# RWKV scan: the scaling of two factors by the decays' exponential moves from VectorE to GpSimd, and the rounding of the GLA output behind it

## The chip, the cores and the metric

The kernel runs on one core of a Trainium2 chip. The time is the device time of one execution in microseconds, and the figure that counts is the median over runs. The engines are TensorE (PE in the profile; PEld is its weight load), VectorE (DVE), ScalarE (ACT), GpSimd (POOL) and SyncE (SP), which here issues the DMAs. Each engine works through its own instructions in order and waits on semaphores that the others raise.

## The reference, cut to what matters

The reference is one layer of a diffusion backbone: an input projection of 256 latent and 256 context tokens, two recurrent mixers in parallel (RWKV-7 and GLA), a gated merge with an output projection, and a SwiGLU feed-forward part. The change touches the RWKV scan. It runs in both directions over the tokens, for 16 heads of dimension 64, and at each token does

```python
sa = jnp.einsum('bhvk,bhk->bhv', s, kk_t)
s = (s * w_t[:, :, None, :] - sa[..., None] * (kk_t * a_t)[:, :, None, :]
     + v_t[..., None] * k_t[:, :, None, :])
```

and, for latent tokens, multiplies the state `s` by `r`. `w_t` is the decay of each channel. The latent tokens start from the state that the context tokens left, for each direction. The GLA mixer gives a second tensor of 1024 values for each latent token, which the merge multiplies by a weight after the scan.

## The kernel before, in words

The kernel is a chain of stages, with a barrier of all engines between them: inputs, the input projection, GLA, the preparation of RWKV, the RWKV scan, the merge with both projections into the feed-forward part, and its down projection. The scan is the function `phase_rwkv_scan`.

It works by chunks of 64 tokens: 512 tokens are 8 chunks, the first 4 of them context and the last 4 latent, and each is done for both directions, forward (`_f`) and backward (`_b`). These 16 half chunks are taken alternately, f, b, f, b. Within a chunk the recurrence becomes small products of 64x64 tiles, 16 for the 16 heads, and the inverse of a triangular matrix that is grown in five levels.

For each half chunk, VectorE first sums the decays' logarithms along the chunk (`prepare`, L1425, tile `b`). ScalarE turns the sum into two exponentials: `es` (L1530, with a minus sign) and `e2` (L1535; the profile calls it `e`). The tile `ldr` holds, in this order, the logarithms of the decays and two factors of the update, each 128 x 512. `prepare1` (L1431) multiplies both factors by `es`, in place, in one VectorE instruction of 128 x 1024. `prepare2` (L1439) and `prepare3` (L1447) multiply two other tiles by `e2` into the query tile `q12` (`q` in the profile). TensorE makes the scores from `q12` and the scaled `ldr` (L1608, L1619, L1625), and VectorE masks them (L1466, L1472, L1477). TensorE also transposes both scaled factors (L1631).

Growth of the inverse: TensorE multiplies (`grow`, L1657), VectorE transposes the result (L1450) and masks it into `step` (L1452, both inputs in SBUF), and TensorE multiplies by it again. After five levels come `close`, `inverse` (L1498), and on TensorE the right side (L1677 and L1679), `u` (L1686), for latent chunks the output (L1698 to L1702), and the state's update (L1714, L1716). VectorE adds the update to the state (L1506) and multiplies the state by its last decay (L1509).

Which of these follow each other is written out by hand in `run`, once for all engines: every engine walks through the same list of names and does those that it has. At one place of the list, `now` is the half chunk being prepared, `lev` the one before, whose inverse grows, and `last` the one before that, whose state is updated. `prepare1(now)` stands between the growth stages 1 and 2 of `lev`. `prepare(ahead)` stands at the end of the list during the context chunks, and behind growth stage 3 in the latent ones.

GpSimd clears the state at the start. Then it waits for the GLA output, which SP loads in chunk 2 (`gla_in`), and splits it into a rounded part and the rest: a cast (L1583) and a subtraction (L1585), each of 128 x 2048, into `yb`. The merge stage is the first to read `yb`. SP loads the next chunk's `ldr` once the scan of the decays, the first query product and the second transposition of the chunk before are done (L1386).

Of the kernel before, what the change touches and what calls it, by code (L numbers as in the profile page):

```python
# [20 lines left out]
P = 128  # L21
# [5 lines left out]
C = 64  # L27
# [10 lines left out]
ALU = mybir.AluOpType  # L38
# [42 lines left out]
def b32(ap):  # L81
    return ap.bitcast(f32)
# [1149 lines left out]
def phase_rwkv_scan(nc, A, out, env, y_sum, yb, raw):  # L1232
# [3 lines left out]
    U8 = PAIRS  # L1236
# [3 lines left out]
    def sm(name, d):  # L1240

        if (name, d) not in names:
            names[name, d] = sem(f"s_{name}_{'fb'[d]}")
        return names[name, d]

    with ExitStack() as st:
# [5 lines left out]
        def pair_of(name, shape, dt=f32):  # L1252
            return [alloc(st, f"{name}_{x}", [P] + shape, dt) for x in "fb"]
# [3 lines left out]
        ldr = pair_of("ldr", [3, U8, C])  # L1257
        b = pair_of("b", [U8, C])
        e2 = pair_of("e2", [U8, C + 1])
        es = pair_of("es", [U8, C])  # L1260
# [28 lines left out]
        def quads(t):  # L1289
            return t.rearrange("p (b u) c -> p b u c", b=2)  # L1290
# [7 lines left out]
        def narrow(p, part=0):  # L1298
            at = part * (BANK // 2)
            return p[:].rearrange("p (b x) -> p b x", b=2)[:, :, at:at + BANK // 2].rearrange("p b (u c) -> p b u c", c=C)  # L1300
# [23 lines left out]
        def latent(c):  # L1324
            return c >= CTX // C
# [10 lines left out]
        def run(step):  # L1336

            def go(name, at, *which):
                if at and name in step:
                    step[name](*at, *which)  # L1340
            go("prepare", HALVES[0])
            for n in range(len(HALVES) + 2):
                d = n % 2
                now = HALVES[n] if n < len(HALVES) else None
                last = HALVES[n - 2] if n >= 2 else None
                lev = HALVES[n - 1] if 1 <= n <= len(HALVES) else None
                ahead = HALVES[n + 1] if n + 1 < len(HALVES) else None
                early = now and latent(now[0]) and last
                go("grow", lev, 0)
                go("stage", lev, 1)  # L1350
                go("rhs", last)
                go("prepare1", now)
                go("grow", lev, 1)
                go("stage", lev, 2)
                go("u", last)
                go("prepare2", now)
                go("grow", lev, 2)
                go("stage", lev, 3)
                if early:
                    go("prepare", ahead)  # L1360
                go("output", last)
                go("prepare3", now)
                go("state", last)
                go("ends", now)
                go("grow", lev, 3)
                go("stage", lev, 4)
                go("scores1", now)
                go("scores2", now)
                go("grow", lev, 4)
                go("close", lev)  # L1370
                go("open", now)
                go("tokens", now)
                go("flips", now)
                if not early:
                    go("prepare", ahead)
                go("inverse", lev)

        with nc.Block() as block:

            @block.sync  # L1380
            def _(sp):
                for c, d in HALVES:
                    at = c * C if d == 0 else (LAST + 4 - c if latent(c) else LAST - 4 - c) * C
                    if c:
                        for n in ("q1", "b", "s2tr"):
                            sp.wait_ge(sm(n, d), c)  # L1386
                    sp.dma_start(ldr[d][:].rearrange("p a u t -> p (a u) t"), dir_d[d, :, :, at:at + C])\
                      .then_inc(sm("in", d), 16)
                    sp.dma_start(kkv[d][:].rearrange("p a u t -> p (a u) t"), shared_d[:, :, at:at + C])\
                      .then_inc(sm("in_kkv", d), 16)  # L1390
                    if c == 0 and d == 0:
                        sp.dma_start(masks[:], A["scan_masks"]).then_inc(sm("masks", 0), 16)
                    if c == 2 and d == 0:
                        sp.dma_start(g[:], yb_d).then_inc(sm("gla_in", 0), 16)
                        raw.prefetch(sp, *first_merge(A))
                    if latent(c):
                        if not first_latent(c):
                            sp.wait_ge(sm("q2", d), c - 4)
                        rat = at_token(c, d)
                        sp.dma_start(rc[d][:], r_d[:, :, rat:rat + C]).then_inc(sm("rin", d), 16)  # L1400

            @block.vector
            def _(dve):
# [22 lines left out]
                                           data1=ldr[d][:, 0].rearrange("p u c -> p (u c)")[:, rev], initial=0.0,  # L1426
                                           op0=ALU.mult, op1=ALU.add).then_inc(sm("b", d), 1)

                def prepare1(c, d):
                    dve.wait_ge(sm("es", d), c + 1)  # L1430
                    dve.tensor_tensor(ldr[d][:, 1:3], ldr[d][:, 1:3], es[d][:].unsqueeze(1).broadcast_to([P, 2, U8, C]),  # L1431
                                      ALU.mult).then_inc(sm("s12", d), 1)

                def prepare2(c, d):
                    dve.wait_ge(sm("in_kkv", d), c * 16 + 16)
                    dve.wait_ge(sm("e2", d), c + 1)
                    if c:
                        dve.wait_ge(sm("rhs", d), c)
                    dve.tensor_tensor(q12[d][:, :, 0, :], kkv[d][:, 0], decays(d, 1), ALU.mult).then_inc(sm("q1", d), 1)  # L1439
# [72 lines left out]
                def output(c, d):  # L1512
                    if not adds(c):
# [2 lines left out]
                    dve.wait_ge(sm("y", d), c - 3)  # L1516
                    dve.wait_ge(sm("ycopy", 1 - d), 2)
                    dve.tensor_tensor(quads(yat), quads(yat), narrow(pb[d]), ALU.add).then_inc(sm("ysum", d), 1)
                run(dict(prepare=prepare, prepare1=prepare1, prepare2=prepare2, prepare3=prepare3, stage=stage, scores1=scores1, scores2=scores2,
                         close=close, open=open_, inverse=inverse, state=state, output=output))  # L1520

            @block.scalar
# [55 lines left out]
            @block.gpsimd  # L1578
            def _(pool):
                for t in S:  # L1580
                    pool.memset(t[:], 0.0).then_inc(sm("cleared", 0), 1)
                pool.wait_ge(sm("gla_in", 0), 16)
                pool.tensor_copy(yb[:, 0], g[:]).then_inc(sm("gla_hi", 0), 1)  # L1583
                pool.wait_ge(sm("gla_hi", 0), 1)
                pool.tensor_tensor(yb[:, 1], g[:], b32(yb[:, 0]), ALU.subtract).then_inc(sm("gla_lo", 0), 1)  # L1585
                pool.wait_ge(sm("gla_lo", 0), 1)
# [1282 lines left out]
```

## Time and profile before

| | |
|---|---|
| median of 3 runs | 2313.04 us |
| single runs | 2306.59, 2313.04, 8365.78 us |
| profiled execution | 2315.64 us |
| its span from first to last instruction | 2313.9 us |
| mean granted TensorE clock | 0.956 of full speed |
| TensorE busy | 2130.2 us, 92% |
| VectorE busy | 1365.2 us, 59% |
| ScalarE busy | 792.7 us, 34% |
| GpSimd busy | 277.5 us, 12% |

The run of 8365.78 us lies far from the others. The shares are means over stages that differ, so the scan has to be read from its own stretch, which the rows below give in us from the start of the span. In a row of the timeline the first figure is the start, the second the duration; in brackets stands how long the engine was idle ahead of the instruction, and who ended that. A wait that is ended by "issue" is one in which the profile shows nothing that the engine waited for.

### The profile page before, as it was taken

Reading aid. Unit: us, or ns where it says so; the run is one execution under the profiler, and the core shown is the slowest. Engines: PE = TensorE matmul, PEld = TensorE weight load, DVE = VectorE, ACT = ScalarE, POOL = GpSimd, SP = SyncE. Lnnn points to the kernel's source line nnn. Section 1 sums busy time; section 2 is a strip of 40 time slices with the busy share of each in tenths; the row PEclk is TensorE's granted clock in tenths of the full one; section 3 lists DMA queues with packets and bytes.
Section 4 is the critical chain, followed back from the end, with each engine's and each line's share of the span. In section 5 each row is a group of like instructions: output and inputs, shape, how many; then the busy total and the mean of one; then the engine's idle time right before and its main releaser. Section 6 shows DMA issues by size and latency. Waiting matters only on the chain. (4 is left out here: it accounts for less than half of the span.)

```text
span 2313.9 us, 41375 instructions
## 1 busy us (share of the span) xinstructions
PE 2130.2 (92%) x18131; PEld 1787.9 (77%) x18131; DVE 1365.2 (59%) x1287; ACT 792.7 (34%) x858; POOL 277.5 (12%) x135
## 2 busy tenths in 40 slices
PE   7679999999899879958889899989999999989997
PEld 3268888888589767758888878868888888868886
DVE  3465666666249437657876658555656566554444
ACT  1232112112252225423433346444343343433332
POOL 0232222223114024301000011000000000000000
PEclk9679999999799989979999999989999999999999
DMA  9979888884544369766342167745565565555552
GB/s 327 349 261 322 326 311 297 314 294 136 165 119 107 87 176 320 254 145 162 81 85 58 31 141 251 285 145 164 182 196 185 186 194 181 194 224 208 191 200 73
DMA packets 406449, 458.53 MB, mean 198 GB/s; under 512 B 107582, under 2 KB 356782, under 8 KB 388766
## 3 DMA queue, kind: packets, MB, share of 16 engines
q1 hardware_dynamic: 398688, 445.24, 60.3%
q10 hardware_dynamic: 7614, 11.10, 1.3%
q8 instruction: 120, 1.97, 0.4%
q14 instruction: 27, 0.22, 0.0%
HBM read 415.98 MB, written 40.32 MB: 197 GB/s over the span
## 5 line engine op out<-in xcount | busy, mean ns | idle before, releaser
L271 PE MATMUL pf<-h,f_w_hi 128*128 128x512 f32 x1320 | 463.9, 395 | 0.0
L270 PE MATMUL pf<-h,f_w_lo 128*128 128x256 f32 x1320 | 367.5, 278 | 0.3 <-DVE h L2503 0.3
L216 DVE TENSOR_TENSOR f_w_lo<-t_w_raw,f_w_hi 128x2048 fp32r<-128x2048 f32 x88 | 201.4, 2289 | 169.3 <-ACT f_w_hi L210 169.3
L271 PEld LDWEIGHTS pf<-h,f_w_hi 128*128 128x128 f32 x1320 | 247.7, 188 | 54.1
L210 ACT ACTIVATE f_w_hi<-t_w_raw 128x2048 fp32r<-128x2048 f32 x88 | 168.9, 1919 | 292.3 <-PE pf L271 283.6
L270 PEld LDWEIGHTS pf<-h,f_w_lo 128*128 128x128 f32 x1320 | 248.3, 188 | 4.6 <-DVE h L2503 0.6
L210 ACT ACTIVATE p_w_hi<-h_w_raw 128x2048 fp32r<-128x2048 f32 (+1 forms) x52 | 96.4, 1901 | 340.7 <-DVE stage L727 252.2
L210 ACT ACTIVATE h<-t_w_raw 128x2048 fp32r<-128x2048 f32 x76 | 144.6, 1912 | 192.9 <-PE d_out L2759 134.3
L262 PE MATMUL p_in<-h,p_w_lo 128*128 128x512 f32 (+1 forms) x512 | 199.3, 389 | 0.0
L260 PE MATMUL p_in<-h,p_w_hi 128*128 128x512 f32 (+1 forms) x512 | 199.3, 389 | 0.0
L261 PE MATMUL p_in<-h,p_w_hi 128*128 128x512 f32 (+1 forms) x512 | 199.3, 389 | 0.0
L2759 PE MATMUL d_out<-h,hid 128*128 128x512 f32 x704 | 176.5, 392 | 10.4 <-DVE d_w_lo L216 10.4
L859 DVE SCALAR_TENSOR_TENSOR late_acc<-h_of_x,siluc,late_acc 128x2048 f32<-128x2048 f32 x60 | 160.4, 2674 | 38.5 <-DMA h_of_x<-in_ada_w 36.8
L216 DVE TENSOR_TENSOR d_w_lo<-t_w_raw,h 128x2048 fp32r<-128x2048 f32 x44 | 100.6, 2291 | 128.2 <-ACT h L210 128.2
L2759 PEld LDWEIGHTS d_out<-h,hid 128*128 128x128 f32 x704 | 133.1, 189 | 38.5 <-DVE d_w_lo L216 10.7
L216 POOL TENSOR_TENSOR p_w_lo<-h_w_raw,p_w_hi 128x2048 fp32r<-128x2048 f32 (+1 forms) x26 | 123.5, 4750 | 314.4 <-ACT p_w_hi L210 314.4
L904 PE MATMUL r_pg<-h_of_x,gate_w 128*128 128x256 f32 x512 | 117.7, 389 | 18.2 <-PEq L101 11.9
L904 PEld LDWEIGHTS r_pg<-h_of_x,gate_w 128*128 128x128 f32 x512 | 99.8, 196 | 40.3 <-issue 26.6
L904 PE MATMUL po<-h_of_x,gate_w 128*128 128x256 f32 x512 | 118.3, 388 | 2.2 <-ACT g_vt L1868 0.9
L904 PEld LDWEIGHTS po<-h_of_x,gate_w 128*128 128x128 f32 x512 | 98.3, 196 | 17.5 <-issue 2.2
L261 PEld LDWEIGHTS p_in<-h,p_w_hi 128*128 128x128 f32 (+1 forms) x512 | 95.7, 187 | 20.6
L262 PEld LDWEIGHTS p_in<-h,p_w_lo 128*128 128x128 f32 (+1 forms) x512 | 95.7, 187 | 20.4
(415 smaller groups left out, 3804.6 us busy)
## 6 DMA issues: line engine op xcount, KB each, us to landing
h_of_x<-in_ada_w SPq DMA_DIRECT2D x64, 1024.0 KB, 5.1
h_w_raw<-in_w_in SPq DMA_DIRECT2D x51, 1024.0 KB, 7.4
t_w_raw<-in_ffn_w_gate SPq DMA_DIRECT2D x44, 1024.0 KB, 5.1
t_w_raw<-in_ffn_w_up SPq DMA_DIRECT2D x44, 1024.0 KB, 5.1
t_w_raw<-in_ffn_w_down SPq DMA_DIRECT2D x44, 1024.0 KB, 4.8
h_w_raw<-in_ada_w SPq DMA_DIRECT2D x32, 1024.0 KB, 8.8
gate_w<-in_w_in SPq DMA_DIRECT2D x32, 1024.0 KB, 5.9
t_w_raw<-in_w_out SPq DMA_DIRECT2D x16, 1024.0 KB, 6.0
```

The costliest lines, as they stand in the source:

```text
L210: act.activation(self.hi[:, m % self.S, 0:w], self.raw[:, s, 0:w], ACT.Copy)\
L216: eng.tensor_tensor(self.lo[:, m % self.S, 0:w], self.raw[:, s, 0:w], b32(self.hi[:, m % self.S, 0:w]), ALU.subtract)\
L260: pe.matmul(o, wh, xh, start=first, stop=False)
L261: pe.matmul(o, wh, xl, start=False, stop=False)
L262: return pe.matmul(o, wl, xh, start=False, stop=last)
L270: pe.matmul(hi, wl, x[:, 0, k, :], start=False, stop=False)
L271: return pe.matmul(both, wh, x[:, :, k, :], start=False, stop=last)
L859: dve.scalar_tensor_tensor(out=acc, in0=self.raw[:, t % 2], scalar=scalar, in1=acc, op0=ALU.mult, op1=ALU.add).then_inc(self.used, 1)
L904: mm = pe.matmul(self.banks[t % nb][:, 0:SEQ], self.raw[:, t % 2, k * P:(k + 1) * P], self.hx[:, k, :], start=k == 0, stop=k == KT - 1)
L2759: return pe.matmul(po[4 * b + c][:], hid[:, part, t, b * P:(b + 1) * P], v[:, s, 512 * c:512 * c + 512], start=first, stop=stop)
```

## The change

`prepare1` is taken from VectorE's list and given to GpSimd, with the same operands and the same wait on `es`. GpSimd walks through `run` with that one name, so it does the 16 multiplies in the order of the half chunks, each when its `es` is ready. The cast and the subtraction of the GLA output, unchanged, now follow the sixteenth multiply. Nothing else is edited: what waits for the scaled factors waits on the same semaphore (`s12`).

```diff
@@ VectorE
-                def prepare1(c, d):
-                    dve.wait_ge(sm("es", d), c + 1)
-                    dve.tensor_tensor(ldr[d][:, 1:3], ldr[d][:, 1:3], es[d][:].unsqueeze(1).broadcast_to([P, 2, U8, C]),
-                                      ALU.mult).then_inc(sm("s12", d), 1)
-
...
-                run(dict(prepare=prepare, prepare1=prepare1, prepare2=prepare2, prepare3=prepare3, stage=stage, scores1=scores1, scores2=scores2,
+                run(dict(prepare=prepare, prepare2=prepare2, prepare3=prepare3, stage=stage, scores1=scores1, scores2=scores2,
                          close=close, open=open_, inverse=inverse, state=state, output=output))
@@ GpSimd
                 for t in S:
                     pool.memset(t[:], 0.0).then_inc(sm("cleared", 0), 1)
+
+                def prepare1(c, d):
+                    pool.wait_ge(sm("es", d), c + 1)
+                    pool.tensor_tensor(ldr[d][:, 1:3], ldr[d][:, 1:3], es[d][:].unsqueeze(1).broadcast_to([P, 2, U8, C]),
+                                       ALU.mult).then_inc(sm("s12", d), 1)
+                run(dict(prepare1=prepare1))
                 pool.wait_ge(sm("gla_in", 0), 16)
                 pool.tensor_copy(yb[:, 0], g[:]).then_inc(sm("gla_hi", 0), 1)
```

## Rows read from the trace of the kernel before

**Rows 1.** Busy time by stretch: from:to, length, engines, PEclk, DMA share, GB/s

```profile
1050.00:1070.00 20.00, 15.26 (x404) 14.72 (x406) 12.77 (x16) 5.98 (x11) 6.57 (x2) 0.83 0.93 287
1100.00:1320.00 220.00, 200.17 (x6272) 195.34 (x6268) 161.77 (x228) 80.29 (x140) 0.00 (x0) 0.99 0.34 67
```

**Rows 2.** Timeline of VectorE around one multiply: start, duration, engine, line, instruction, idle before

```profile
1047.12 0.69 DVE L1452 TENSOR_TENSOR step_f<-turned_f,masks 128x512 f32<-128x512 f32 x1
1047.73 1.22 DVE L1431 TENSOR_TENSOR ldr_b<-ldr_b,es_b 128x1024 f32<-128x1024 f32 x1
1049.17 0.72 DVE L1450 STREAM_TRANSPOSE turned_f<-pb 128x512 f32<-128x512 f32 x1 [0.22 <-PE pb L1657]
```

**Rows 3.** Timeline of ScalarE and TensorE in the same stretch

```profile
1045.80 0.72 ACT L1530 ACTIVATE es_b<-b_b,refs 128x512 f32<-128x512 f32 x1 [0.78 <-DVE b_b L1425]
...
1047.93 1.13 PE L1657 MATMUL pb<-grown_f,step_f 64*64 64x64 f32 x32
```

**Rows 4.** GpSimd's multiply in the GLA stage: count, duration ns min/median/max

```profile
L1834 POOL TENSOR_TENSOR K<-k,E x16: 2345/2364/3402, 684.0 to 759.5; 128x1024 f32<-128x1024 f32 x16
```

**Rows 5.** Timeline around the rounding of the GLA output

```profile
1056.06 2.05 POOL L1583 CAST yb<-b_gla 128x2048 fp32r<-128x2048 f32 x1 [63.45 <-DMA b_gla<-gla_y_scratch]
1058.19 4.53 POOL L1585 TENSOR_TENSOR yb<-b_gla,yb 128x2048 fp32r<-128x2048 f32 x1
...
1059.78 0.72 DVE L1450 STREAM_TRANSPOSE turned_f<-pb 128x512 f32<-128x512 f32 x1 [3.42 <-PE pb L1657]
1060.53 2.74 DVE L1452 TENSOR_TENSOR step_f<-turned_f,masks 128x512 f32<-128x512 f32 x1
...
1063.32 0.86 PE L1657 MATMUL pa<-grown_f,step_f 64*64 64x64 f32 x14 [0.24 <-DVE step_f L1452]
```

**Rows 6.** Timeline of GpSimd and VectorE in the GLA stage

```profile
703.33 5.93 POOL L1834 TENSOR_TENSOR K<-k,E 128x1024 f32<-128x1024 f32 x2 [4.31 <-ACT E L1888]
703.64 3.39 DVE L1986 TENSOR_TENSOR Q<-q,E 128x1024 f32<-128x1024 f32 x1
706.96 1.35 DVE L1974 COPY_PREDICATED ez<-gm,pl 128x512 f32<-128x512 uint32 x2
```

**Rows 7.** Waits from 1010 to 1146: us in total, times, longest

```profile
PE pb L1657 <- issue: 6.5, 7, 2.9
...
PE pa L1686 <- issue: 4.4, 2, 2.5
```

**Rows 8.** Timeline of SP's queue and of TensorE around one such halt

```profile
1044.48 0.52 SPq L1387 DMA_DIRECT2D ldr_f<-rwkv_dir_scratch  x1
...
1051.14 0.97 PE L1686 MATMUL pa<-rhs_b,xt_b 64*64 64x64 f32 x25 [1.82 <-issue]
```

**Rows 9.** Timeline of ScalarE and VectorE in three latent half chunks

```profile
1169.44 0.72 ACT L1530 ACTIVATE es_f<-b_f,refs 128x512 f32<-128x512 f32 x1 [1.26 <-DVE b_f L1425]
...
1171.05 0.69 DVE L1509 TENSOR_TENSOR S_b<-S_b,e_end_b 128x512 f32<-128x512 f32 x1
...
1191.11 0.72 ACT L1530 ACTIVATE es_b<-b_b,refs 128x512 f32<-128x512 f32 x1 [1.26 <-DVE b_b L1425]
...
1192.16 0.69 DVE L1447 TENSOR_TENSOR q_f<-rc_f,e_f 128x512 f32<-128x512 f32 x1 [1.09 <-PE pb L1702]
...
1193.95 0.69 DVE L1506 TENSOR_TENSOR S_f<-S_f,pa 128x512 f32<-128x512 f32 x1 [1.10 <-PE pa L1716]
...
1258.82 0.72 ACT L1530 ACTIVATE es_f<-b_f,refs 128x512 f32<-128x512 f32 x1 [1.26 <-DVE b_f L1425]
...
1262.18 0.69 DVE L1506 TENSOR_TENSOR S_b<-S_b,pa 128x512 f32<-128x512 f32 x1 [1.10 <-PE pa L1716]
```

**Rows 10.** Timeline around the last half chunk's exponential

```profile
1281.36 0.72 ACT L1530 ACTIVATE es_b<-b_b,refs 128x512 f32<-128x512 f32 x1 [1.26 <-DVE b_b L1425]
...
1286.70 0.69 DVE L1452 TENSOR_TENSOR step_b<-turned_b,masks 128x512 f32<-128x512 f32 x1
...
1288.47 1.09 PE L1625 MATMUL pb<-q_f,ldr_f 64*64 64x64 f32 x31
```

## The prediction

> **What bounds the kernel now.** Read the stretches first. The scan runs from about 998 to 1342 us; in its steady part TensorE is busy 200.17 of 220 us and VectorE 161.77 [rows 1]. So neither engine's total is the limit alone: the scan is one chain that goes from TensorE to VectorE and back, sixteen times over (a half chunk is one chunk of one direction), and what counts is which wait ends last at each link.
>
> Read next VectorE in order of time around one moved multiply [rows 2]. The reader is to see three things: the growth step (L1452) ends at 1047.81; the multiply by the exponentials (L1431) follows at once, for 1.22 us; and the transposition behind it still has to wait 0.22 us for TensorE's growth product (L1657). That product began at 1047.93 [rows 3], 0.12 us after the growth step, not after the multiply. The multiply thus lies entirely beside TensorE's product, and the chain passes through the growth step. The multiply's input, the exponential on ScalarE, begins at 1045.80 and takes 0.72 us [rows 3], so it is ready at 1046.52, in front of the growth step and not behind it.
>
> **What leaves VectorE: nothing gained.** Sixteen multiplies of 1.22 us, 19.5 us of busy time, go. Their cover is TensorE's growth product, 1.13 us [rows 3]; without them VectorE waits about 1.4 us there instead of 0.22. Only if that product ended earlier would any of the 19.5 be gained.
>
> **What GpSimd pays.** Its multiply of the same size (128x1024, two inputs in SBUF) takes 2.36 us in the median, at most 3.40 [rows 4]. I take 2.36, as nothing else is queued there. The result is wanted by the scores (L1608), in the written order four growth stages later, so the multiply's own length is hidden, except in the first half chunk, where nothing covers it: 2.36 - 1.22 = 1.1 us.
>
> **What it does to VectorE.** While GpSimd rounded the GLA output, a growth step asked for at 1060.53 took 2.74 us instead of 0.69: it ended at 1063.27, 0.55 after GpSimd's subtraction (1058.19 + 4.53 = 1062.72) [rows 5]. A transposition begun at 1059.78, inside the same subtraction, kept its 0.72. In the GLA stage a VectorE multiply of two SBUF tiles took 3.39 us beside a GpSimd multiply, and the predicated copies right behind it, one input from PSUM, 0.68 each beside the next one [rows 6]; that VectorE multiply got in between the two of GpSimd that take 5.93 together. So: VectorE instructions with both inputs in SBUF stand still for the whole of a GpSimd multiply, the others don't, and the waiter goes next. The growth step, the scaling of the state by its last decay (L1509) and the second query product (L1447) have both inputs in SBUF; the rows show the wait on the first alone, and I give it to all three.
>
> The Trainium skill says the same more widely (SBUF — State Buffer, Who interferes with whom): any VectorE instruction with two SBUF inputs contends with a GpSimd instruction that reads SBUF. The rows agree for the growth step and the GLA multiply, which waited, and for the transposition and the copies, which did not; no row shows it for L1509 or L1447. Taken narrowly, for the growth step alone, the rows would drop term B below and make the sum 14.0 instead of 18.9.
>
> **Term A, context half chunks and the first latent one.** Here the scan of the decays closes a step, so the exponential comes just ahead of the growth step. GpSimd starts some 0.08 us after its release (1056.06 + 2.05 to 1058.19 [rows 5]), so it holds from 1046.60 to 1048.96 and the growth step ends at 1048.96 + 0.55 = 1049.51 instead of 1047.81: 1.70 us late, and TensorE's next product with it. Eight half chunks of this pattern give 13.6, with the first one's 1.1 in all 14.7.
>
> Part comes back. TensorE's stream also halts with nothing to wait for, mostly in the growth product or the product behind it: 6.5 and 4.4 us in this stretch [rows 7]. One such halt ends at 1051.14, 6.7 us after the queue issued the next chunk's loads at 1044.48 [rows 8]. If its end hangs on those transfers and not on TensorE's progress, the new wait lies inside it. The ends are 0 and 10.9 back. I take half, 5.5, since the longest halts (2.9 and 2.5) exceed the 1.70 that they could hide and some lie elsewhere in the step. A = 14.7 - 5.5 = 9.2.
>
> **Term B, the next six half chunks (latent, all but the last).** The decays' scan is early here, and GpSimd's multiply falls on the state update. Twice it hits the state's scaling: exponential at 1169.44, GpSimd until 1172.60, scaling ends 1173.15 instead of 1171.74, 1.4 late [rows 9]. Four times it hits the second query product, behind which the state's addition is queued. Of these the first: GpSimd until 1191.11 + 3.16 = 1194.27, query product until 1194.82, addition at about 1194.8 instead of 1193.95, 0.8 late; the last, by the same sum from 1258.82, 0.3 late at 1262.18. Their mean, 0.5, four times, and 1.4 twice: B = 4.9. It is carried on by the growth step and the score copy queued behind. Ends: 0 (TensorE's scores cover it) and 6.0 (0.8 four times).
>
> **Term C, the rounding.** It follows the last multiply. From 1281.36 [rows 10]: multiply until 1284.5; one waiting query product (0.55); cast 2.05, until about 1287.2; the state's scaling, 0.55; subtraction 4.53, until about 1292.3. The growth step due at 1286.70 then ends at 1292.8 instead of 1287.39, 5.4 late. The score product that needs the copy behind it began at 1288.47, 1.08 after that step; less some 0.7 for the copy, a slack of 0.4. So 5.0. Where it stood before, only 0.24 us reached TensorE [rows 5], which is saved: C = 4.8. Ends: 0, if both fall into gaps, and 6.0, without the slack and with the subtraction ahead of the scaling (5.4 + 0.55). The rounded tensor itself is wanted only in the next stage.
>
> No transfer is added; SP's loads wait, as before, for the decays' scan, the first query product and the last transposition of the chunk before, and move with them. GpSimd's queue holds only the sixteen multiplies and the rounding, and ScalarE's next exponential of the same direction comes a whole chunk later.
>
> **Sum.** 9.2 + 4.9 + 4.8 = 18.9 us, against the profiled execution's 2315.64: 2334.5. That execution lies 2.6 above the median, 2313.04; on the median the forecast is **2332**. By the ends of the terms: 3.8 + 0 + 0 = 4 to 14.7 + 6.0 + 6.0 = 27, so 2317 to 2340. About 2% (46 us) is what a measurement here can tell from no change.
>
> **Rivals.**
> *VectorE released.* Place: the transposition behind each multiply. If it were VectorE's queue that makes the chain late, taking 1.22 us out of each half chunk would give up to 19.5 us: 2294. It decides where the growth product has ended before the multiply would have. For it: VectorE is the second fullest engine [rows 1]. Against it: the 0.22 us wait behind the multiply [rows 2]. Chance 0.09.
> The Trainium skill (Perfetto Trace Analysis, Optimizing Scalar/DVE Operations) holds that handing work to another engine may pay where VectorE is saturated, and warns that GpSimd shares a read port with it; at 161.77 of 220 us the trace shows it unsaturated.
>
> *Hidden anyway.* TensorE's halts swallow the whole of A, and TensorE's scores B; the rounding falls into gaps. Then 0 to 4 us: about 2315. For it: the halts' 10.9 us. Against: they are nine, and two of them alone hold 5.4 [rows 7]. Chance 0.15.
>
> *GpSimd loses the race.* In A its multiply asks about 0.5 us before the growth step (1046.60 against 1047.12). If it came later, VectorE would go first, GpSimd would hold until 1047.81 + 2.4 = 1050.2 and hit the next growth step, asked for at about 1049.9 (1049.17 + 0.72): it would end at 1050.75 instead of 1050.6, 0.15 late. A would be 1.2 + 1.1 = 2.3, the sum 12.0: 2325. Chance 0.10.
>
> *TensorE's clock.* In the 20 us from 1050, 4.7 of them idle on TensorE, its granted clock was 0.83 of full speed (2.4 GHz); in the steady part it was 0.99 [rows 1]. If the new waits brought the first value everywhere, 200 us of products would grow by 0.99/0.83, about 38 us, on top of 18.9: 2370, slower by over 2%. It decides if waits of 1.7 us, a half chunk apart, do what a halt of 2.9 [rows 7] and its neighbours did there; against it, they add at most 1.7 us of idle time to a half chunk. Chance 0.04.
>
> The change does what it says in any case: each multiply waits for its own exponential alone.
>
> **How the numbers follow.** Forecast (4 to 27 us) 0.62; released 0.09; hidden 0.15; race lost 0.10; clock 0.04. The range leaves out the released case and the clock, takes in the hidden one with the spread of a few us between runs, and the terms' upper ends with 5 to spare: 2310 to 2345. By the bound of 2%, the forecast and the three rivals below it are all within: same 0.94, slower 0.05, faster 0.01.
>
> **What would show it.** Sixteen GpSimd multiplies near 2.4 us from the exponentials on; eight growth steps of VectorE at about 2.4 us instead of 0.69, and waits of TensorE's growth product for them near 1.6; two state scalings near 2.1; after the last multiply a growth step near 4.5. The transposition that followed the multiply waits for TensorE longer than 0.22. The forecast is wrong if the growth steps stay at 0.69 (no block), or if they are long and the scan (998 to 1342) is as short as before: then the halts took everything.

## The result, and the profile after

The changed kernel takes 2328.5 us in the median (2326.99 to 2333.0) against 2311.69: ratio 1.0085, 95% interval 1.007 to 1.010, or 16 to 23 us slower. The ratio leaves out the execution of 8365.78 us, which lifts the median of the kernel before; so it gives 19.6 us where the medians lie 16.8 apart. The forecast was 2332, 18.9 us over the median of 2313.04. The two profiled executions are only 11.35 us apart (2326.99 and 2315.64), as the one before lies 4 us above its median and the one after 1.5 below; so terms are read from both traces, and sums from timed runs.

The first line of the profile's page, busy time by engine, has the trade at once: VectorE has lost sixteen multiplies, yet is busy for longer than before (1365.2 us), because instructions that stand still count as busy.

```profile
PE 2127.8 (92%) x18131; PEld 1784.6 (77%) x18131; DVE 1370.9 (59%) x1271; ACT 792.4 (34%) x858; POOL 316.1 (14%) x151
```

The timeline of the changed kernel at the place of [rows 2, 3] shows the block:

```profile
1051.19 0.72 ACT L1525 ACTIVATE es_b<-b_b,refs 128x512 f32<-128x512 f32 x1 [0.78 <-DVE b_b L1425]
...
1051.99 2.36 POOL L1580 TENSOR_TENSOR ldr_b<-ldr_b,es_b 128x1024 f32<-128x1024 f32 x1 [15.42 <-ACT es_b L1525]
...
1052.51 2.39 DVE L1447 TENSOR_TENSOR step_f<-turned_f,masks 128x512 f32<-128x512 f32 x1
...
1054.96 1.15 PE L1658 MATMUL pb<-grown_f,step_f 64*64 64x64 f32 x32 [1.45 <-DVE step_f L1447]
1056.22 0.72 DVE L1445 STREAM_TRANSPOSE turned_f<-pb 128x512 f32<-128x512 f32 x1 [1.32 <-PE pb L1658]
```

GpSimd starts 0.08 after the exponential and takes 2.36. The growth step asks at 1052.51 and ends at 1054.90, 0.55 after GpSimd; TensorE waits 1.45 for it. The transposition behind waits 1.32 where it waited 0.22: the freed time of VectorE is idle time. Seven growth steps look like this one (1.98 to 2.39 us). Eight were forecast; the timeline shows what became of the other:

```profile
1071.08 2.34 POOL L1580 TENSOR_TENSOR ldr_f<-ldr_f,es_f 128x1024 f32<-128x1024 f32 x1 [16.72 <-ACT es_f L1525]
...
1073.56 1.08 PE L1658 MATMUL pa<-first_b,step_b 64*64 64x64 f32 x29 [2.76 <-issue]
...
1075.50 0.69 DVE L1447 TENSOR_TENSOR step_b<-turned_b,masks 128x512 f32<-128x512 f32 x1
```

TensorE halted there for 2.76 us, so the growth step was asked for 2.08 us after GpSimd had finished, and kept its 0.69: this block was hidden in a halt.

In the latent half chunks, the same timeline at the places of [rows 9]:

```profile
1156.07 2.52 DVE L1504 TENSOR_TENSOR S_f<-S_f,e_end_f 128x512 f32<-128x512 f32 x1
...
1199.65 0.69 DVE L1442 TENSOR_TENSOR q_f<-rc_f,e_f 128x512 f32<-128x512 f32 x1 [0.22 <-PE pb L1703]
...
1200.26 2.38 POOL L1580 TENSOR_TENSOR ldr_b<-ldr_b,es_b 128x1024 f32<-128x1024 f32 x1 [19.89 <-ACT es_b L1525]
...
1202.16 1.02 DVE L1504 TENSOR_TENSOR S_f<-S_f,e_end_f 128x512 f32<-128x512 f32 x1
...
1221.61 2.91 POOL L1580 TENSOR_TENSOR ldr_f<-ldr_f,es_f 128x1024 f32<-128x1024 f32 x1 [18.98 <-ACT es_f L1525]
...
1244.74 2.85 DVE L1442 TENSOR_TENSOR q_f<-rc_f,e_f 128x512 f32<-128x512 f32 x1 [0.89 <-PE pb L1703]
```

Two state scalings stand still, as forecast, but for longer (2.52 against some 2.1): GpSimd begins 0.38 us ahead of the first (1155.69 against 1156.07), where 0.81 was reckoned. Of the four query products two stand still (2.85 and 2.10); in two half chunks the query product was first, and at 1221.61 it is GpSimd that waits (2.91). The scaling behind those two took 1.02 and 0.94. The race was in the forecast, though at another place.

Around the last multiply, timeline of the changed kernel (compare [rows 10]):

```profile
1291.89 2.36 POOL L1584 CAST yb<-b_gla 128x2048 fp32r<-128x2048 f32 x1
1294.33 4.83 POOL L1586 TENSOR_TENSOR yb<-b_gla,yb 128x2048 fp32r<-128x2048 f32 x1
...
1295.45 4.25 DVE L1447 TENSOR_TENSOR step_b<-turned_b,masks 128x512 f32<-128x512 f32 x1
...
1300.39 1.83 PE L1626 MATMUL pb<-q_f,ldr_f 64*64 64x64 f32 x32 [4.83 <-DVE first_f L1461]
1302.01 1.92 PE L1658 MATMUL pa<-grown_b,step_b 64*64 64x64 f32 x32
```

And the stretch behind it, in the view by stretches (the columns of [rows 1]):

```profile
1300.00:1305.00 5.00, 4.61 (x104) 4.61 (x106) 2.53 (x4) 0.60 (x1) 0.00 (x0) 0.66 0.01 3
```

The growth step stands still for the subtraction, TensorE for 4.83 us. Then comes what the forecast had only as a rival for the whole stretch: the granted clock is 0.66 right after, and two products take 1.83 and 1.92 us instead of about 1.1. The same happened once before, behind the first state scaling that stood still (timeline of the changed kernel, then the view by stretches):

```profile
1160.63 1.97 PE L1626 MATMUL pb<-q_f,ldr_f 64*64 64x64 f32 x32 [2.55 <-DVE first_f L1461]
1162.39 1.86 PE L1658 MATMUL pa<-grown_b,step_b 64*64 64x64 f32 x32
```

```profile
1160.00:1165.00 5.00, 4.37 (x96) 4.37 (x98) 2.44 (x4) 0.60 (x1) 0.00 (x0) 0.66 0.01 3
```

Behind the second scaling TensorE waited 2.57 us and the granted clock stayed at 1.00, as it did from 1085 to 1150, where the waits for growth steps are near 1.5.

Last, TensorE's waits in the stretch of [rows 7], one line of the kernel before (1010 to 1146), then those of the changed kernel (1010 to 1152):

```profile
PE pb L1657 <- DVE step_f L1452: 3.2, 2, 1.6
```

```profile
PE pb L1658 <- DVE step_f L1447: 8.7, 5, 3.3
...
PE pb L1658 <- DVE step_b L1447: 4.3, 3, 1.5
...
PE pa L1658 <- issue: 2.8, 1, 2.8
PE pb L1632 <- issue: 2.0, 1, 2.0
PE pa L1687 <- issue: 0.9, 1, 0.9
```

The halts in the growth product and the one behind are down from 10.9 to 3.7 us (5.7 with one elsewhere). The growth product's waits for growth steps are up from 3.2 to 13.0, and lie partly where halts were.

### The profile page after: what moved, and what is told of

It is laid out like the page before. It is cut to its first block and busy times, and to the rows that moved or that the text cites. A ratio compares the mean times of both kernels' runs of the same rounds, so it can differ in the third digit from the quotient of the medians.

```text
span 2325.2 us, 41375 instructions
## 1 busy us (share of the span) xinstructions
PE 2127.8 (92%) x18131; PEld 1784.6 (77%) x18131; DVE 1370.9 (59%) x1271; ACT 792.4 (34%) x858; POOL 316.1 (14%) x151
## 5 line engine op out<-in xcount | busy, mean ns | idle before, releaser
L261 PEld LDWEIGHTS p_in<-h,p_w_hi 128*128 128x128 f32 (+1 forms) x512 | 95.7, 187 | 20.7
L260 PEld LDWEIGHTS p_in<-h,p_w_hi 128*128 128x128 f32 (+1 forms) x512 | 95.7, 187 | 20.4
```

The costliest lines, as they stand in the source:

```text
L260: pe.matmul(o, wh, xh, start=first, stop=False)
L261: pe.matmul(o, wh, xl, start=False, stop=False)
```

## The experiments

Ratios are to the kernel before, with 95% intervals; 0.001 is 2.3 us.

**Is VectorE's freed time worth anything?** e1:

```diff
-dve.tensor_tensor(ldr[d][:, 1:3], ldr[d][:, 1:3], es[d][:].unsqueeze(1).broadcast_to([P, 2, U8, C]), ALU.mult)
+dve.tensor_tensor(ldr[d][:, 1:3, :, 0:1], ldr[d][:, 1:3, :, 0:1], es[d][:, :, 0:1]..., ALU.mult)
```

> The kernel before, with the multiply on VectorE cut from 64 tokens of each chunk to one (16 instead of 1024 columns), so VectorE loses about 1.1 us sixteen times and nothing is given to GpSimd. The second exponential is set to zero so that the numbers stay finite; the scan's output is not the reference's. Theory (the multiply lies beside TensorE's growth product): within 3 us of the kernel before, the transposition behind it waits about 1.3 us for TensorE instead of 0.22. Rival (VectorE's queue makes the chain late, and the move gave something back that the block then took): up to 16 x 1.1 = 18 us faster, ratio 0.992.

Measured: 1.0006 (0.9993 to 1.0018). The timeline of e1:

```profile
1157.64 0.18 DVE L1431 TENSOR_TENSOR ldr_b<-ldr_b,es_b 128x16 f32<-128x16 f32 x1
1159.08 0.72 DVE L1450 STREAM_TRANSPOSE turned_f<-pb 128x512 f32<-128x512 f32 x1 [1.26 <-PE pb L1657]
```

The multiply costs 0.18 instead of 1.22, and the wait behind it grows by the same 1.04. Taking the work off VectorE could gain nothing here; that rival is out.

**Is it the block or the late factors?** e4 holds GpSimd's multiply back until the growth step is through; e5 leaves the multiplies on VectorE and adds useless ones on GpSimd; e6 adds useless writes.

```diff
+# e4
+lev = HALVES[2 * c + d - 1]
+pool.wait_ge(sm("step", lev[1]), lev[0] * GROW + 2)
+# e5, behind the same wait on es, sixteen times (yb and masks flattened)
+pool.tensor_tensor(yb[:, 0, 0:4], masks[:], masks[:], ALU.mult)
+# e6, likewise
+pool.memset(b32(yb[:, 0]), 0.0)
```

> As e3 (multiplies on GpSimd, rounding in its old place), but each multiply waits besides until the growth step that it used to follow on VectorE is done. Theory: that growth step goes first and keeps its 0.69 us; GpSimd then holds until about 0.2 us past the point where the next growth step asks, so each half chunk loses about 0.2: 15 x 0.2 + 1.1 = about 4 us slower than the kernel before, ratio 1.002. Rival (what costs is that the factors come late): later still than in e3, so at least its 14 us.

Measured: 1.0016 (1.0001 to 1.0031), 3.7 us. Timeline of e4:

```profile
1047.99 2.35 POOL L1583 TENSOR_TENSOR ldr_b<-ldr_b,es_b 128x1024 f32<-128x1024 f32 x1 [14.10 <-DVE step_f L1447]
1049.20 0.72 DVE L1445 STREAM_TRANSPOSE turned_f<-pb 128x512 f32<-128x512 f32 x1 [1.36 <-PE pb L1662]
1049.95 0.93 DVE L1447 TENSOR_TENSOR step_f<-turned_f,masks 128x512 f32<-128x512 f32 x1
```

The factors come later than in e3, and the kernel is faster than e3 (1.0055, from 1.0037 to 1.0072, below): it is not their lateness that costs. The next growth step meets the last 0.4 us of the multiply and takes 0.93.

> The kernel of e2 (multiplies on VectorE, rounding last), with sixteen extra GpSimd multiplies of the same size on constant tiles, each started by the same exponential as in the changed kernel; nobody needs their result. Theory (VectorE's instructions with two SBUF inputs stand still for a GpSimd multiply): e2's 4.8 plus A without the first half chunk's 1.1 plus B, 13.0, in all about 18 us slower, ratio 1.0077, and growth steps near 2.4 us. Rival (what costs is that the scaled factors come later from the slower engine): as e2, about 5 us slower, since the factors are scaled where they were.

Measured: 1.0044 (1.0027 to 1.0061), 10 us, between the two expectations. GpSimd's instruction was shorter than I had assumed, in the view of its line in e5 (ns min/median/max):

```profile
L1588 POOL TENSOR_TENSOR yb<-masks x16: 1894/1894/2681, 1001.3 to 1285.1; 128x1024 fp32r<-128x1024 f32 x16
```

and on the timeline of e5 a growth step beside it:

```profile
1050.61 1.92 DVE L1452 TENSOR_TENSOR step_f<-turned_f,masks 128x512 f32<-128x512 f32 x1
```

With one tile as both inputs it takes 1.89 instead of 2.36 us, so each growth step is 1.23 late and not 1.70. Reckoned again in the forecast's way: 8 x 1.23 - 5.5 + 2 x 0.93 = 6.2 for the blocks, with the four query products near 0; the step from e2 to e5 is 0.0032, 7.4 us, with some 5 us of doubt. Work that nobody wants costs this by itself.

> As e5, but the sixteen extra GpSimd instructions only write (a memset of 128x2048, near 2 us by the 0.53 us of the trace's 128x512), they read no SBUF. If only a reading GpSimd instruction stops VectorE: as e2, about 5 us slower, growth steps at 0.69 us. If any GpSimd instruction does: about 16 us slower, growth steps near 2.

Measured: 1.0010 (0.9996 to 1.0024), as e2. The same view of e6, of GpSimd's line and of VectorE's growth step:

```profile
L1588 POOL MEMSET yb<- x16: 1804/1804/1807, 999.1 to 1275.7; 128x2048 f32 x16
L1452 DVE TENSOR_TENSOR step_b<-turned_b,masks x40: 691/692/694, 1024.7 to 1322.2; 128x512 f32<-128x512 f32 x40
```

Sixteen writes of 1.80 us, at the same points, and no backward growth step over 694 ns. These writes stopped nobody. That is the second half of the rule in the Trainium skill (SBUF — State Buffer, Who interferes with whom), which limits the contention to a GpSimd instruction that reads SBUF; the runs agree.

**The rounding, term C.** e2 moves the rounding alone, e3 the multiplies alone, e9 is the changed kernel again, e10 holds its rounding back further.

```diff
+# e2, on the kernel before, ahead of the rounding
+for d in range(2):
+    pool.wait_ge(sm("s12", d), NCH)
+# e3, on the changed kernel: the rounding inside prepare1, behind the multiply
+if (c, d) == (1, 1):
+    pool.wait_ge(sm("gla_in", 0), 16)
...
+# e10, on the changed kernel, ahead of the rounding
+pool.wait_ge(sm("step", 1), NCH * GROW)
```

> The kernel before, with the multiplies left on VectorE; only the rounding of the GLA output is moved behind the last multiply. This is term C alone. Theory: the last half chunks' growth step stands still for the subtraction, about 4.8 us slower (5.0 less the 0.24 given back where the rounding stood), ratio 1.002. Rival (it falls into gaps): no change.

> The changed kernel, with the rounding put back to where it was before: on GpSimd between the fourth and the fifth multiply. These are terms A and B without C. Theory: 9.2 + 4.9 = 14.1 us slower than the kernel before, ratio 1.006, with the blocked growth steps near 2.4 us as in the changed kernel. Rival (the rounding is the main cost): about 0 to 5 us slower.

> The changed kernel itself, for a comparison with e10 against the same runs of the kernel before: 1.0085 again, about 20 us slower.

> The changed kernel, with the rounding held until VectorE's last growth step is done (in the trace of before at 1327, 14 us ahead of the scan's end; behind it VectorE has only transpositions and additions from PSUM). Theory (term C is the growth step standing still for the subtraction): 4 to 6 us less than e9, so about 14 us over the kernel before, ratio 1.006, like e3. Rival (the rounding itself, wherever it stands, costs nothing, and the last half chunk's loss has another cause): as e9.

Measured: e2 1.0012 (1.0000 to 1.0024), e3 1.0055 (1.0037 to 1.0072), e9 1.0086 (1.0071 to 1.0101), e10 1.0043 (1.0028 to 1.0059). So A + B is 10 to 13 us and the rest, C, 7 (against e3) to 10 (against e10), each with some 5 us of doubt. e2 doesn't show the same C. There VectorE's last multiply comes 14.3 us behind its exponential (1291.83 against 1277.53), and the timeline of e2 shows that the subtraction meets another instruction:

```profile
1295.54 5.00 DVE L1439 TENSOR_TENSOR q_b<-kkv_b,e_b 128x512 f32<-128x512 f32 x1
1300.46 0.70 DVE L1450 STREAM_TRANSPOSE turned_f<-pa 128x512 f32<-128x512 f32 x1
```

The first query product isn't on the chain; only what is queued behind it is late, and the half chunk takes 23.0 us instead of 20.8. The expectation had taken the place for the same, which it was not.

**The halts, the refund in A.** e7 and e8 cut the chunk's loads to a row each, in the kernel before and in the changed one.

```diff
+if c:
+    sp.dma_start(ldr[d][0:1, 0, 0:1, :], dir_d[d, 0:1, 0:1, at:at + C])
+    sp.dma_start(kkv[d][0:1, 0, 0:1, :], shared_d[0:1, 0:1, at:at + C])
...
```

> The kernel before, with the scan's loads cut to one row of 256 B after the first chunk of each direction (for the latent factor, after the first latent chunk), so the values are stale and the output is not the reference's; the exponentials are set to constants so that the numbers stay finite. Theory of the refund in term A: TensorE's halts without a wait (10.9 us in the context half chunks, about as much in the latent ones) end when transfers queued behind the chunk's loads land, so they shrink and the kernel gets 10 to 20 us faster, ratio 0.991 to 0.996. Rival: the halts belong to TensorE's own stream; they stay and the time does not change.

> The changed kernel, cut in the same way as e7. Theory: with no halts to hide in, the moved multiplies cost A without its refund, 14.7, plus B 4.9 plus C 4.8 = 24 us more than e7. Rival (the halts hid nothing): as much more than e7 as the changed kernel is above the kernel before, 17 to 20 us.

Measured: e7 0.9947 (0.9929 to 0.9966), e8 1.0044 (1.0026 to 1.0062); their medians, 2293.81 and 2318.19, are 24.4 us apart, and by the ratios 22.4, against 19.6 for the real pair: more, but not by more than the doubt of some 5 us. TensorE's waits without a releaser in e7, from 990 to 1345:

```profile
PE pb L1664 <- issue: 4.0, 3, 3.1
PE pb L1638 <- issue: 1.1, 1, 1.1
PE pa L1693 <- issue: 0.7, 1, 0.7
PE pb L1705 <- issue: 0.6, 1, 0.6
PE pb L1707 <- issue: 0.2, 1, 0.2
```

They are 6.6 us in place of 23.6 in the kernel before (15.8 in the changed one). So the halts come with the loads. In e8 they are 4.6 us, and all eight growth steps stand still (1.51 to 2.40 us). The half chunk's length then comes clean, as the distance of two instructions of the same line on VectorE's timeline, first in e7, then in e8:

```profile
1094.53 0.67 DVE L1505 SCALAR_TENSOR_TENSOR xt_f<-pa,half_eye 128x512 f32<-128x512 f32 x1
1110.85 0.67 DVE L1505 SCALAR_TENSOR_TENSOR xt_b<-pa,half_eye 128x512 f32<-128x512 f32 x1
1127.15 0.67 DVE L1505 SCALAR_TENSOR_TENSOR xt_f<-pa,half_eye 128x512 f32<-128x512 f32 x1
...
1145.94 0.69 DVE L1505 SCALAR_TENSOR_TENSOR xt_b<-pa,half_eye 128x512 f32<-128x512 f32 x1 [0.89 <-PE pa L1672]
```

```profile
1103.41 0.67 DVE L1500 SCALAR_TENSOR_TENSOR xt_f<-pa,half_eye 128x512 f32<-128x512 f32 x1
1121.19 0.67 DVE L1500 SCALAR_TENSOR_TENSOR xt_b<-pa,half_eye 128x512 f32<-128x512 f32 x1
1138.97 0.67 DVE L1500 SCALAR_TENSOR_TENSOR xt_f<-pa,half_eye 128x512 f32<-128x512 f32 x1
...
1162.42 0.69 DVE L1500 SCALAR_TENSOR_TENSOR xt_b<-pa,half_eye 128x512 f32<-128x512 f32 x1 [0.73 <-PE pa L1673]
```

16.32 against 17.78: 1.46 us for one blocked growth step, where 1.70 was reckoned. Then 18.79 against 23.45: 4.66 us for one blocked growth step and one blocked state scaling, so 3.2 for the scaling, where 1.4 was reckoned. The next half chunk, with the other scaling alone, loses 3.4. In both the granted clock falls behind the scaling in e8 (to 0.68 from 1155 to 1160, to 0.79 from 1180 to 1185), and stays at 1.00 in e7. The four half chunks with the query products differ by -0.8 to 0.2 us, and the one with the rounding by 7.4.

The traces also bear on what TensorE lacks in a halt. The kernel before, in the view of the DMA queues from 1183 to 1184 (packets, MB, share of 16 engines) and on TensorE's timeline:

```profile
q8 instruction: 1, 0.02, 8.2%
```

```profile
1186.43 0.21 PE L1686 MATMUL pa<-rhs_f,xt_f 64*64 64x64 f32 x1 [1.88 <-issue]
```

The packet of 16 KB, in the queue that the profile calls `instruction`, starts at 1183.56 and takes 1.32 us; the halt ends 1.55 us after it. Each of the ten halts over 1 us in the scan of the kernel before, and each of the five in the changed one, ends 1.4 to 1.6 us after such a packet, though they come only every 4.7 us. So TensorE may stand without its next instructions there. That is inferred, not shown, as no run moves these packets alone.

**A version that beats both.** Two attempts on the kernel before, with the multiplies on VectorE: the same loads, spread over the growth products.

```diff
+# e11: the second and the third load wait
+sp.wait_ge(sm("level", d), (c - 1) * GROW + 2)
...
+sp.wait_ge(sm("level", d), (c - 1) * GROW + 4)
+# e12: five parts, the second to the fifth behind products 1 to 4, the latent factor behind 5
+sp.dma_start(ldr[d][:, 0], dir_d[d, :, 0:U8, at:at + C])
+for n in (1, 2):
+    sp.wait_ge(sm("level", d), (c - 1) * GROW + n)
+    sp.dma_start(ldr[d][:, n], dir_d[d, :, n * U8:(n + 1) * U8, at:at + C])
...
```

> The kernel before, with the next chunk's loads spread out: the second waits until the second growth product of that direction, the third until the fourth; e7 showed that the loads cost 12 us through TensorE's halts. If a halt is as long as the queue of packets in front of it: up to 12 us faster, ratio 0.995 to 0.999. If every load holds TensorE up once, whenever it is issued: no change, or slower where a load now comes late.

> The kernel before, with the next chunk's loads cut into parts of at most 256 KB and spread over the five growth products of that direction: the decays' logarithms at once, the two factors behind products 1 and 2, the two shared tensors behind 3 and 4, the latent factor behind 5. If a halt of TensorE is as long as the queue of packets ahead of what it waits for: most of e7's 12 us, 5 to 10 us faster than the kernel before, ratio 0.996 to 0.998. If the halts hang on something that spreading doesn't touch: no change, as in e11 or weaker.

Measured: e11 0.9986 (0.9975 to 0.9997), e12 0.9965 (0.9948 to 0.9981), 2302.37 us against 2310.57. The first load of e11 is as large as before, and its halts stay at 22.4 us; in e12 they are 9.5. Two thirds of e7's gain is had by cutting and spreading.

## Why the prediction was right, and where it was off

- **Nothing gained on VectorE**: right (e1); the wait that it put at 1.4 us is 1.32.
- **GpSimd 2.36 us, VectorE stands still and ends 0.55 later**: right to the hundredth in the trace, and the block is the cause (e4, e5). The doubt whether the state's scaling and the query product are blocked too is settled: 2.52 and 2.85 us.
- **Term A, 9.2**: the gross price per half chunk was too high, 1.46 against 1.70. The refund was right in kind: halts fell by 5 us in that stretch, and one of the eight blocks fell into a halt whole. Its size, half of the halts by a guess, is confirmed only within some 5 us (22.4 without loads against 19.6 with them). That the medians without loads are 24.4 us apart, as is the sum without the refund, is luck: half chunk by half chunk they split otherwise, with scalings and rounding dearer than reckoned, growth steps and query products cheaper.
- **Term B, 4.9**: the place was right. The state's scaling was mis-sized, low: 1.4 us late was reckoned, the scaling ended 1.83 late, and without loads a half chunk lost 3.2 to 3.4, with a drop of the clock that the term left out. The query products were put too high: two of the four won the race, and without loads none cost anything that can be told. A and B together were 14.1; e3 and e10 measure 10 to 13, which does not exclude 14.1.
- **Term C, 4.8**: mis-sized, low. The last half chunk takes 28.3 and 29.3 us in the profiles of the changed kernel and 22.5 in the kernel before: 5.8 and 6.7 where 5.0 was reckoned. The rounding alone, against e3 and e10 (24.0 and 23.6), is 4.3 to 5.7. The wait itself is as reckoned (4.83); the term left out the clock behind it, some 1.5 us for two products. The timed runs give 7 to 10 with some 5 us of doubt, and what else would fill up to 10 stays open. Of the 8.2 us between the profiled executions of e9 and e10, 3.4 lie ahead of the scan, where the two kernels are the same.
- The **sum** was right, 18.9 against 16 to 23, in part by luck: growth steps and query products were put too high, scalings and rounding too low. The rival of the clock holds behind the wait of 4.83 us and behind one of the two near 2.6, not for those of 1.5: from 1100 to 1320 the granted clock is 0.98 after 0.99.

## What to carry to other kernels

Before work is handed from VectorE to GpSimd, look in the trace at what VectorE does in the time that GpSimd will need: each instruction there with both inputs in SBUF stands still, and if it is on the chain, most of its wait counts (1.46 of 1.70 us for a growth step). Where TensorE's own wait gets long, as behind the scalings and the rounding here, its clock can fall and add to the price. Work that lies beside another engine's product is free where it is; moving it can only cost. If it must move, hold it until the instruction on the chain is through: e4 costs 3.7 us where e3 costs 12.7.

## What the runs showed of the hardware

- GpSimd's multiply of 128x1024 takes 2.36 us with two different inputs and 1.89 with one tile as both. Its memset of 128x2048 takes 1.80 and blocks no VectorE instruction.
- VectorE's two-input instruction ends 0.55 us after the GpSimd instruction that it waited for (growth step, 1054.90 against 1054.35).
- TensorE's halts without a visible wait come with large loads: 23.6 us with two or three loads of up to 768 KB a half chunk, 9.5 with parts of 256 KB spread out, 6.6 with almost none. The fifteen halts over 1 us before and after the change end 1.4 to 1.6 us after a 16 KB packet of the queue `instruction`.
- After 4.83 us of idle time TensorE's granted clock was 0.66 of full speed over the next 5 us, a mean between its two levels, and back at 1.00 in the 5 us after that. After 2.55 us it was 0.66 once, and after 2.57 us it stayed at 1.00.
